# Splitting the last three key slabs of a decoder step into a high and a low part

## The chip, the cores and the metric

The kernel runs on the eight cores of one Trainium2 chip (trn2). Each core runs the same program on its own 128 prompt tokens and one of the eight sample sequences; the cores don't talk to each other. The metric is the device time in microseconds of the slowest core.

## The reference

One layer of a decoder, for 1024 prompt tokens and for 8 sequences of 4 new tokens each, with the same weights:

```python
h = x @ w_in + b_in                       # conv value | conv gate | pool input
u = a * sigmoid(g)
o_conv = silu(group_norm(causal depthwise conv of width 31 over u))
o_pool = (trailing means over 2/4/8/16 positions - p) @ pool_w * pool_scale
x = layer_norm(ALPHA * x + concat(o_conv, o_pool) @ w_out)
k, v = mem @ xk_w, mem @ xv_w             # prompt; 256 memory tokens, 4 heads x 256
x = layer_norm(ALPHA * x + softmax(x @ xq_w @ k.T / 16) @ v @ xo_w)
x = layer_norm(ALPHA * x + relu(x @ w1 + b1)**2 @ w2 + b2)
```

The model width is 1024 and the hidden width 4096. Outputs are x of both groups, k and v, and the last rows of the convolution's and the pooling's inputs. The change is in `mem @ xk_w`. Each core multiplies all 256 memory tokens.

## The kernel before

**Slabs.** All weights come as slabs of 128 x 1024 float32 (512 KB): twelve for the input (g, a, p), K0 to K7 for the keys, V0.0 to V0.3 and V1.0 for the values, E0 to E7 (w_out), V1.1 to V1.3, Q, XO, H and Y. SP issues the loads in this order (lines 398 to 420) into a ring of ten slots. A load waits until the slab before it in its slot is done with (`load`, line 370): for a slab that is split, until its low part is made, for another one until its product is over. So slab n waits for slab n - 10 in the first half of the program. Between the slabs SP also loads the memory tokens, constants, and, once K7's product is over (line 403), 1 MB of sample keys.

**Two ways to multiply.** A plain slab is multiplied as float32, each product being two matmuls on TensorE. A split slab is first copied by ScalarE into a rounded high part of type fp32r (`split_high`, line 876). VectorE then subtracts it from the slab for the low part (`split_low`, line 1223). Products with high and low parts together give the same precision. For most slabs the low part is a float16 scaled by 4096. For the V slabs (`VALUES`, line 72) it is an unscaled fp32r part that lies in one of three places (`V_LOWS = 3`, `v_low`), and the third slab before must be used up before a place is written again. The high parts and the scaled low parts have nine places (`SPLIT_SLOT`, lines 91 to 93): six of their own and three in room that the convolution's arrays leave. Places 6 and 7 are to be had once the taps are over.

**The memory tokens** are split as well: ScalarE makes the high part (line 923), VectorE the low part in two instructions (line 1334, semaphore `mem_low`). VectorE comes to it only when all taps of the convolution are done (`taps`, lines 1266 to 1333).

**The order on TensorE** (from line 447) is: g, a and p; K0 to K7 plain (lines 469 to 476); the means of GroupNorm (line 505), which need the finished convolution; V0.0 and V0.1 (`v_slab`, line 478, three products of 512 columns per block of 128); the pooling's map; the squares of GroupNorm; V0.2; the scale of GroupNorm (line 530, needs VectorE's reciprocal of line 1347); V0.3, V1.0, then E and the first LayerNorm. V1.1 to V1.3 come between that LayerNorm's products. The engines go through their instructions in program order and meet only by semaphores. K's lines:

```python
for j in range(NB):
    pe.wait_ge(*arrived(n))
    begin(name)
    for k in range(NB):
        ins = pe.matmul(ps(name)[:, 0:NMEM], block_of(slab_at(n), k), mem[:, k], ...)
    end(name, ins)
```

**ScalarE** evicts each K (`k_out_of`, line 900), and after some of them it makes high parts: `split_high((0, 0, 1, 2, 2, 1, 1, 1)[j])`, line 927. **VectorE** does, after the memory's low part, three low parts (line 1336), the centring of GroupNorm (line 1340), six low parts in a given order of kinds (line 1345), and the reciprocal (line 1347).

Of the kernel before, what the change touches and what calls it, by code (L numbers as in the profile page):

```python
# [19 lines left out]
NB = D // P  # L20
# [11 lines left out]
NMEM = 256  # L32
# [10 lines left out]
UP = 4096.0  # L43
# [14 lines left out]
SLABS = [f"{kind}{i}" for kind, i in IN_ORDER] + [f"K{j}" for j in range(NB)]  # L58
# [4 lines left out]
NSLAB = len(SLABS)  # L63
S_OF = {name: n for n, name in enumerate(SLABS)}


N_IN = len(IN_ORDER)
KV = [n for n, name in enumerate(SLABS) if name[0] in "KV"]

PLAIN_PAIRS = (0, 2, 4, 7, 10, 13)  # L70
PLAIN = [S_OF[name] for name in ("Q5", "XO7") + tuple(f"H{2 * pair + i}" for pair in PLAIN_PAIRS for i in range(2))]
VALUES = [n for n in KV if SLABS[n][0] == "V"]
SPLIT = [n for n in range(N_IN, NSLAB) if n not in PLAIN and SLABS[n][0] != "K"]
SCALED = [n for n in SPLIT if n not in VALUES]
V_LOWS = 3
RING = 10


# [9 lines left out]
SPLITS = 6  # L88
MORE_SPLITS = 3

FIRST_TURN = 13
SPLIT_SLOT = [i % (SPLITS + 2) for i in range(FIRST_TURN)]
SPLIT_SLOT += [(8, 5, 6, 7, 0, 1, 2, 3, 4)[(i - FIRST_TURN) % (SPLITS + MORE_SPLITS)] for i in range(FIRST_TURN, len(SPLIT))]

LAST_BY_POOL = 2

# [73 lines left out]
def decoder_step(nc, first_rows, memT, slabs, pool_w, params, consts, group_rows, dec_k, dec_v,  # L170
                 yT, v_out, states_out):
    f32, f32r, f16 = mybir.dt.float32, mybir.dt.float32r, mybir.dt.float16
    ALU = mybir.AluOpType
    ACT = mybir.ActivationFunctionType
# [64 lines left out]
    mem = at("mem", [P, NB, NMEM], f32, first)  # L239
    memr = at("mem_high_low", [P, NB, 2, NMEM], f32r, first + 8192)  # L240
    v_low = at("v_low", [P, V_LOWS, SLAB], f32r, first + 24576)
# [24 lines left out]
    def sem(name):  # L266
        if name not in sems:
            sems[name] = ctx.enter_context(nc.semaphore(name))
        return sems[name]
# [4 lines left out]
    def ps(name):  # L274
        return banks[:, BANK[name], :]
# [16 lines left out]
    def arrived(n):  # L292

        return sem(f"slab_in{SLOT[n]}"), 16 * SLOT[:n + 1].count(SLOT[n])

    def slab_at(n):

        if n == 0:
            return first_in[:, :, TX:]
        if SLOT[n] < RING:  # L300
            return ring[:, SLOT[n], :]
        if SLOT[n] in ONCE:
            return late_slots[:, ONCE.index(SLOT[n]), :]
        m = KV_SLOTS.index(SLOT[n])
        return kT[:, m * NB // 2:(m + 1) * NB // 2].rearrange("p j n -> p (j n)") if m < 2 else v[:, m - 2, :]

    def high_done(n):

        return sem("w_high_done"), SPLIT.index(n) + 1

    def low_done(n):

        if n in VALUES:
            return sem("v_low_done"), VALUES.index(n) + 1
        return sem("w_low_done"), SCALED.index(n) + 1

    def used(n):

        name = SLABS[n]
        kind, _, part = name.partition(".")  # L320
        if kind[0] == "V":
            if int(part) == NB // 2 - 1:
                return filled(kind + "1")
            return sem("v_slab_used"), (NB // 2 - 1) * int(kind[1]) + int(part) + 1
        if kind[0] == "Y":
            if int(part) == DOWN_PARTS - 1:
                return filled(kind)
            return sem("down_slab_used"), (DOWN_PARTS - 1) * int(kind[1]) + int(part) + 1
        return filled(name)

    def high_slot(n):
        slot = SPLIT_SLOT[SPLIT.index(n)]
        return w_high[:, slot, :] if slot < SPLITS else more_high[slot - SPLITS][:]

    def low_slot(n):
        if n in VALUES:
            return v_low[:, VALUES.index(n) % V_LOWS, :]
        slot = SPLIT_SLOT[SPLIT.index(n)]
        return w_low[:, slot, :] if slot < SPLITS else more_low[slot - SPLITS][:]

    def split_before(n):

        i = SPLIT.index(n)
        same = [m for m, slot in zip(SPLIT[:i], SPLIT_SLOT) if slot == SPLIT_SLOT[i]]
# [14 lines left out]
    def block_of(slab, k):  # L359
        return slab[:, k] if len(slab.shape) == 3 else slab[:, k * P:(k + 1) * P]  # L360
# [69 lines left out]
    def _(pe):  # L430
# [23 lines left out]
        for n, (kind, i) in enumerate(IN_ORDER):  # L454
            name = f"{kind}{i}"
# [5 lines left out]
            for k in range(NB):  # L461
                if n == 0:
                    x_arrived(k)
                ins = pe.matmul(ps(name)[:, lo:TX], block_of(slab_at(n), k), x[:, k, lo:TX], start=k == 0, stop=k == NB - 1)  # L464
# [4 lines left out]
        for j in range(NB):  # L469
            name = f"K{j}"  # L470
            n = S_OF[name]
            pe.wait_ge(*arrived(n))
            begin(name)
            for k in range(NB):
                ins = pe.matmul(ps(name)[:, 0:NMEM], block_of(slab_at(n), k), mem[:, k], start=k == 0, stop=k == NB - 1)  # L475
            end(name, ins)

        def v_slab(part, i):
# [30 lines left out]
        for g in range(PB):  # L509
            name, a = mixed_at(g)  # L510
# [3 lines left out]
            ins = pe.matmul(ps(name)[:, a:a + T], poolw[:, g], delta[:, g], start=True, stop=True)  # L514
# [4 lines left out]
        for i in range(CB):  # L519
            pe.wait_ge(sem("gn_squared"), i // 2 + 1)  # L520
            ins = pe.matmul(ps("GV")[0:GROUPS_OF_CONV, 0:T], to_groups[:, i], gn_sq[:, i], start=i == 0, stop=i == CB - 1)
# [4 lines left out]
        for i in range(CB):  # L526
            name, a = scaled_by(i)
            if a == 0:
                begin(name)
            ins = pe.matmul(ps(name)[:, a:a + T], from_groups[:, i], rstd[0:GROUPS_OF_CONV], start=True, stop=True)  # L530
# [217 lines left out]
        for j in range(NB):  # L748
            ins = pe.matmul(ps("DS")[0:HEADS * ST, 0:NMEM], qz[:, j], dk[:, j], start=j == 0, stop=j == NB - 1)
# [6 lines left out]
        for m in range(MB):  # L756
            n = HEADS * ST
            ins = pe.transpose(ps("DT")[:, m * n:(m + 1) * n], dprob[:, m * P:(m + 1) * P], ident[0:n, 0:n])
# [21 lines left out]
        for j in range(NB):  # L780
            if j % 4 == 0:
                pe.wait_ge(*freed(f"DO{j // 4}"))
            ins = pe.transpose(ps("DOT")[:, j * ST:(j + 1) * ST], sample_out[:, j * P:(j + 1) * P], ident[0:ST, 0:ST])
# [13 lines left out]
        for j in range(EARLY):  # L797
            n = S_OF[f"H{j}"]
            begin(f"H{j}")
            pe.wait_ge(*arrived(n))  # L800
            for k in range(NB):
# [4 lines left out]
                ins = pe.matmul(ps(f"H{j}")[:, 0:T + 2], block_of(slab_at(n), k), early[:, k], start=k == 0, stop=k == NB - 1)  # L806
            end(f"H{j}", ins)
        linears([f"H{j}" for j in range(EARLY, EARLY + TOGETHER)], set_b, range(NB), 1, ln_out(2), lambda k: xn[:, k])
        j = EARLY + TOGETHER
# [39 lines left out]
    def _(act):  # L849
# [26 lines left out]
        def split_high(count=1):  # L876

            for _ in range(count):
                n = highs.pop(0)
                act.wait_ge(*arrived(n))  # L880
                if split_before(n) is not None:
                    act.wait_ge(*used(split_before(n)))
                elif SPLIT_SLOT[SPLIT.index(n)] == SPLITS:

                    act.wait_ge(sem("carry_1"), 1)
                    act.wait_ge(sem("conv_done"), len(TAP_ORDER))
                    act.wait_ge(sem("delta_done"), 2 * PB)
                    act.wait_ge(sem("states_gathered"), 4)
                elif SPLIT_SLOT[SPLIT.index(n)] == SPLITS + MORE_SPLITS - 1:

                    act.wait_ge(sem("conv_mixed"), CB)
                    act.wait_ge(sem("conv_16"), CB)
                    act.wait_ge(sem("conv_split"), CB)
                act.activation(high_slot(n), slab_at(n), ACT.Copy, scale=1.0 if n in VALUES else UP).then_inc(sem("w_high_done"), 1)  # L894

        def split_highs_after(name):

# [25 lines left out]
            act.activation(memr[:, 4 * h:4 * h + 4, 0], mem[:, 4 * h:4 * h + 4], ACT.Copy).then_inc(sem("mem_high"), 1)  # L923
        for j in range(NB):
            k_out_of(j)
            split_high((0, 0, 1, 2, 2, 1, 1, 1)[j])

        act.wait_ge(*freed(f"K{NB - 1}"))
        gather("kT_out", kT[:, :, 0:MEM_OUT], NB)
# [3 lines left out]
        act.wait_ge(sem("gn_centred"), 2)  # L933
        for h in range(2):
            act.activation(gn_sq[:, 2 * h:2 * h + 2], gn[:, 2 * h:2 * h + 2], ACT.Square).then_inc(sem("gn_squared"), 1)
        split_high()
        for g in range(PB):
            name, a = mixed_at(g)
            act.wait_ge(*filled(name))
            mixed, scale = ps(name)[:, a:a + T], col("pool_scale", g)  # L940
# [110 lines left out]
        n = HEADS * ST  # L1051
# [162 lines left out]
    def _(dve):  # L1214
        tt, ts, stt = dve.tensor_tensor, dve.tensor_scalar, dve.scalar_tensor_tensor
# [7 lines left out]
        def split_low(count=1, of=SPLIT):  # L1223

            for _ in range(count):
                n = next(n for n in lows if n in of)
                lows.remove(n)
                dve.wait_ge(*high_done(n))
                if n in VALUES:
                    i = VALUES.index(n)  # L1230
                    if i >= V_LOWS:
                        dve.wait_ge(*used(VALUES[i - V_LOWS]))
                    tt(low_slot(n), slab_at(n), high_slot(n).bitcast(f32), ALU.subtract).then_inc(sem("v_low_done"), 1)
                    continue
                stt(low_slot(n), slab_at(n), UP, high_slot(n).bitcast(f32), ALU.mult, ALU.subtract)\  # L1235
                    .then_inc(sem("w_low_done"), 1)
# [95 lines left out]
        for h in range(2):  # L1332
            dve.wait_ge(sem("mem_high"), h + 1)
            tt(memr[:, 4 * h:4 * h + 4, 1], mem[:, 4 * h:4 * h + 4], memr[:, 4 * h:4 * h + 4, 0].bitcast(f32), ALU.subtract)\
                .then_inc(sem("mem_low"), 1)
        split_low(3)
        for name, a, n, to in (("GM", 0, TP, 0), ("GMs", C_COLS - ST, ST, TP)):
            dve.wait_ge(*filled(name))
            mean = ps(name)[:, 0:CB * n].rearrange("p (i n) -> p i n", i=CB)
# [1 line left out]
        dve.wait_ge(sem("gn_centred"), 2)  # L1341
        dve.sem_inc(*read("GM"))
        dve.sem_inc(*read("GMs"))
        for kind in (SCALED, VALUES, SCALED, VALUES, SCALED, SCALED):
            split_low(of=kind)
        dve.wait_ge(*freed("GV"))
        dve.reciprocal(rstd[0:GROUPS_OF_CONV], rstd[0:GROUPS_OF_CONV]).then_inc(sem("gn_rstd"), 1)
# [2 lines left out]
        for i in range(CB):  # L1350
            name, a = scaled_by(i)
# [138 lines left out]
        n = HEADS * ST  # L1490
# [182 lines left out]
```

## Time and profile before

| | us |
|---|---|
| three runs | 264.40, 282.85, 282.18 |
| their median | 282.18 |
| the profiled execution | 264.44 |
| span of its slowest core (core 1) | 262.7 |
| spans of its cores | 260.1 to 262.7 |
| TensorE busy on core 1 | 249.1 (95%) |
| VectorE busy | 209.7 (80%) |
| ScalarE busy | 153.6 (58%) |

The profile is of one execution. PE is TensorE, PEld its weight loads, DVE VectorE, ACT ScalarE, SP the engine that issues the loads. Times are microseconds from the start of the span. "bank" is an accumulator in PSUM. A plain float32 product shows as two MATMUL records. A matmul's recorded length overlaps with the next one's, so the pace of products is read from the time that many of them take together, or from the distance of their starts. A granted clock of 1.00 is 2.4 GHz, and 0.50 is 1.2 GHz.

### The profile page before, as it was taken

Reading aid. Unit: us, or ns where it says so; the run is one execution under the profiler, and the core shown is the slowest. Engines: PE = TensorE matmul, PEld = TensorE weight load, DVE = VectorE, ACT = ScalarE, POOL = GpSimd, SP = SyncE. Lnnn points to the kernel's source line nnn. Section 1 sums busy time; section 2 is a strip of 40 time slices with the busy share of each in tenths; the row PEclk is TensorE's granted clock in tenths of the full one; section 3 lists DMA queues with packets and bytes.
Section 4 is the critical chain, followed back from the end, with each engine's and each line's share of the span. In section 5 each row is a group of like instructions: output and inputs, shape, how many; then the busy total and the mean of one; then the engine's idle time right before and its main releaser. Section 6 shows DMA issues by size and latency. Waiting matters only on the chain.

```text
span 262.7 us, 5427 instructions; the slowest of 8 cores (260.1 to 262.7 us)
## 1 busy us (share of the span) xinstructions
PE 249.1 (95%) x2033; PEld 229.8 (87%) x2033; DVE 209.7 (80%) x449; ACT 153.6 (58%) x302; POOL 46.8 (18%) x78
## 2 busy tenths in 40 slices
PE   6799999999999999999999999999999999999960
PEld 5699998888878998897669999999999999999960
DVE  0159999996786899878756897998989799996635
ACT  0200152463699854896584569787997887766013
POOL 0000000000060303400021573121121001221323
PEclk9689999999999999999999999999999999999996
DMA  6999999844799997447889935886999999992002
GB/s 144 296 344 342 333 350 322 263 152 152 225 326 294 318 331 316 143 180 238 277 309 299 325 127 216 261 301 173 282 352 310 341 336 344 341 305 105 2 0 82
DMA packets 18665, 66.70 MB, mean 254 GB/s; under 512 B 2088, under 2 KB 2856, under 8 KB 18256
## 3 DMA queue, kind: packets, MB, share of 16 engines
q1 hardware_dynamic: 18496, 66.05, 76.3%
q8 instruction: 16, 0.26, 0.4%
q10 hardware_dynamic: 144, 0.32, 0.3%
q14 instruction: 9, 0.07, 0.1%
HBM read 65.37 MB, written 0.99 MB: 253 GB/s over the span
## 4 chain that ended last, share of the span: by engine, by line
PE 89%; DVE 4%; DMA 3%; issue 1%; ACT 1%; DVEq 0%; SPq 0%; ACTq 0%
PE bank L538 29%; PE bank L542 14%; PE bank L475 11%; PE bank L464 10%; PE bank L566 7%; DMA first_in<-first_rows_in 3%; PE bank L490 2%; PE bank L492 2%; PE bank L491 2%; PE bank L724 2%; PE bank L648 2%; PE bank L806 1%; PE bank L702 1%; PE bank L768 1%; PE bank L592 1%
## 5 line engine op out<-in xcount | busy, mean ns | idle before, releaser
L1235 DVE SCALAR_TENSOR_TENSOR w_low<-ring,w_high 128x1024 f16<-128x1024 f32 x58 | 72.3, 1277 | 4.8 <-ACT w_high L894 4.2
L894 ACT ACTIVATE w_high<-ring 128x1024 fp32r<-128x1024 f32 x66 | 67.1, 1049 | 10.7 <-DMA ring<-slabs_in 4.9
L538 PE MATMUL bank<-hidden,w_high 128*128 128x264 f32 x256 | 35.7, 290 | 0.0
L538 PE MATMUL bank<-tokens_b,w_high 128*128 128x264 f32 x216 | 34.6, 298 | 0.4 <-DVE tokens_b L1437 0.4
L538 PEld LDWEIGHTS bank<-hidden,w_high 128*128 128x128 f32 x256 | 32.3, 189 | 0.0
L1280 DVE SCALAR_TENSOR_TENSOR conv_sum<-conv_in,par,conv_sum 128x128 f32<-128x128 f32 x105 | 30.0, 355 | 0.0
L538 PEld LDWEIGHTS bank<-tokens_b,w_high 128*128 128x128 f32 x216 | 28.5, 189 | 1.1 <-issue 1.0
L475 PE MATMUL bank<-mem,ring 128*128 128x256 f32 x128 | 27.8, 379 | 0.0
L475 PEld LDWEIGHTS bank<-mem,ring 128*128 128x128 f32 x128 | 24.3, 190 | 3.3
L464 PEld LDWEIGHTS bank<-first_in,ring 128*128 128x128 f32 x176 | 25.6, 202 | 0.0
L464 PE MATMUL bank<-first_in,ring 128*128 128x162 f32 (+1 forms) x176 | 25.6, 310 | 0.0
L538 PE MATMUL bank<-tokens_a,w_high 128*128 128x264 f32 x120 | 19.2, 296 | 0.0
L542 PE MATMUL bank<-hidden,w_low 128*128 128x132 f16 x256 | 17.8, 221 | 0.0
L542 PE MATMUL bank<-tokens_b,w_low 128*128 128x132 f16 x216 | 16.1, 221 | 0.0
L538 PEld LDWEIGHTS bank<-tokens_a,w_high 128*128 128x128 f32 x120 | 15.9, 189 | 0.1
L542 PEld LDWEIGHTS bank<-hidden,w_low 128*128 128x128 f16 x256 | 14.9, 97 | 0.8
L982 ACT ACTIVATE squares<-z 128x132 f32<-128x132 f32 (+1 forms) x18 | 5.9, 350 | 16.5 <-DVE z L1376 11.3
L1166 POOL TENSOR_TENSOR tokens_a<-pool_delta,tokens_a 128x132 fp32r<-128x132 f32 x4 | 4.4, 1121 | 60.3 <-ACT pool_delta L942 60.3
L1156 POOL TENSOR_SCALAR hidden<-full_h 128x264 f16<-128x264 f32 x15 | 7.8, 517 | 35.8 <-DVE full_h L1577 35.8
L542 PEld LDWEIGHTS bank<-tokens_b,w_low 128*128 128x128 f16 x216 | 12.8, 97 | 0.9
L566 PE MATMUL bank<-normed,ring 128*128 128x132 f32 x112 | 13.4, 276 | 0.0
L566 PEld LDWEIGHTS bank<-normed,ring 128*128 128x128 f32 x112 | 13.1, 190 | 0.1
(171 smaller groups left out, 433.2 us busy)
## 6 DMA issues: line engine op xcount, KB each, us to landing
ring<-slabs_in SPq DMA_DIRECT2D x95, 512.0 KB, 10.7
kT<-slabs_in SPq DMA_DIRECT2D x8, 512.0 KB, 7.5
v<-slabs_in SPq DMA_DIRECT2D x8, 512.0 KB, 9.5
late_slabs<-slabs_in SPq DMA_DIRECT2D x4, 512.0 KB, 5.4
mem<-memT_in SPq DMA_DIRECT2D x1, 1024.0 KB, 14.5
sample_k<-dec_k_in SPq DMA_DIRECT2D x1, 1024.0 KB, 9.8
sample_v<-dec_v_in SPq DMA_DIRECT2D x1, 1024.0 KB, 6.0
first_in<-first_rows_in SPq DMA_DIRECT2D x2, 435.0 KB, 6.9
```

The source lines that it names most:

```text
L464: ins = pe.matmul(ps(name)[:, lo:TX], block_of(slab_at(n), k), x[:, k, lo:TX], start=k == 0, stop=k == NB - 1)
L475: ins = pe.matmul(ps(name)[:, 0:NMEM], block_of(slab_at(n), k), mem[:, k], start=k == 0, stop=k == NB - 1)
L490: pe.matmul(ps(name), high, high_slot(n)[:, columns], start=k == 0, stop=False)
L491: pe.matmul(ps(name), high, low_slot(n)[:, columns], start=False, stop=False)
L538: return pe.matmul(ps(name)[:, 0:2 * T], block_of(high_slot(n), k % NB), t[0][:, k].rearrange("p s n -> p (s n)"), start=start, stop=stop)
L542: return pe.matmul(ps(name)[:, 0:T], block_of(low_slot(n), k % NB), t[1][:, k], start=False, stop=False)
L566: ins = pe.matmul(ps(name)[:, 0:T], block_of(slab_at(n), k), plain(k), start=k == 0, stop=k == NB - 1)
L894: act.activation(high_slot(n), slab_at(n), ACT.Copy, scale=1.0 if n in VALUES else UP).then_inc(sem("w_high_done"), 1)
L982: act.activation(squares[:, both], z[:, both], ACT.Square).then_inc(sem(f"ln{n}_squared"), 1)
L1156: return pool.tensor_scalar(out, in_, MOST, -MOST, ALU.min, ALU.max)
L1235: stt(low_slot(n), slab_at(n), UP, high_slot(n).bitcast(f32), ALU.mult, ALU.subtract)\
L1280: ins = stt(out, moved, weight, out, ALU.mult, ALU.add)
```

## The change

K5, K6 and K7 become split slabs with an unscaled fp32r low part like V's. They take their turns in V's three places for low parts, ahead of V0.0. Each is multiplied in 24 products of 256 columns: 8 blocks by the high part with the memory's high and low part, then 8 blocks of the low part with the memory's high part. TensorE waits ahead of the first of these products for the slab's high part and for the memory's low part (`mem_low`, 2), and ahead of the last eight for the slab's low part. ScalarE makes the high parts of K5 and K6 behind K2's eviction, K7's and V0.0's behind K3's, and so on, and two instead of one behind GroupNorm's squares. VectorE makes five unscaled low parts behind the memory's, and seven instead of six behind the centring. The places of the high parts are renumbered for the three slabs more. The semaphore of the unscaled low parts has a new name.

```diff
-VALUES = [n for n in KV if SLABS[n][0] == "V"]
-SPLIT = [n for n in range(N_IN, NSLAB) if n not in PLAIN and SLABS[n][0] != "K"]
-SCALED = [n for n in SPLIT if n not in VALUES]
+FIRST_SPLIT_KEY = 5
+UNSCALED = [n for n in KV if n >= S_OF[f"K{FIRST_SPLIT_KEY}"]]
+SPLIT = [n for n in range(N_IN, NSLAB) if n not in PLAIN and (n not in KV or n in UNSCALED)]
+SCALED = [n for n in SPLIT if n not in UNSCALED]
 V_LOWS = 3
+FIRST_UNSCALED_LOWS = 5
...
-FIRST_TURN = 13
+FIRST_TURN = 16
 SPLIT_SLOT = [i % (SPLITS + 2) for i in range(FIRST_TURN)]
-SPLIT_SLOT += [(8, 5, 6, 7, 0, 1, 2, 3, 4)[(i - FIRST_TURN) % (SPLITS + MORE_SPLITS)] for i in range(FIRST_TURN, len(SPLIT))]
+SPLIT_SLOT += [(8, 0, 1, 2, 3, 4, 5, 6, 7)[(i - FIRST_TURN) % (SPLITS + MORE_SPLITS)] for i in range(FIRST_TURN, len(SPLIT))]
...
         for j in range(NB):
             name = f"K{j}"
             n = S_OF[name]
-            pe.wait_ge(*arrived(n))
             begin(name)
-            for k in range(NB):
-                ins = pe.matmul(ps(name)[:, 0:NMEM], block_of(slab_at(n), k), mem[:, k], start=k == 0, stop=k == NB - 1)
+            if n in UNSCALED:
+                pe.wait_ge(*high_done(n))
+                pe.wait_ge(sem("mem_low"), 2)
+                for k in range(NB):
+                    for h in range(2):
+                        pe.matmul(ps(name)[:, 0:NMEM], block_of(high_slot(n), k), memr[:, k, h], start=k + h == 0, stop=False)
+                pe.wait_ge(*low_done(n))
+                for k in range(NB):
+                    ins = pe.matmul(ps(name)[:, 0:NMEM], block_of(low_slot(n), k), memr[:, k, 0], start=False, stop=k == NB - 1)
+            else:
+                pe.wait_ge(*arrived(n))
+                for k in range(NB):
+                    ins = pe.matmul(ps(name)[:, 0:NMEM], block_of(slab_at(n), k), mem[:, k], start=k == 0, stop=k == NB - 1)
             end(name, ins)
...
         for j in range(NB):
             k_out_of(j)
-            split_high((0, 0, 1, 2, 2, 1, 1, 1)[j])
+            split_high((0, 0, 2, 2, 2, 2, 1, 1)[j])
...
-        split_high()
+        split_high(2)
         for g in range(PB):
...
-        split_low(3)
+        split_low(FIRST_UNSCALED_LOWS)
...
-        for kind in (SCALED, VALUES, SCALED, VALUES, SCALED, SCALED):
+        for kind in (SCALED, UNSCALED, UNSCALED, SCALED, UNSCALED, SCALED, SCALED):
             split_low(of=kind)
```

## Rows read from the trace of the kernel before

**Rows 1.** The spans and granted clocks by core.

```profile
core 1: 262.7 us, clock 0.978
core 3: 260.1 us, clock 0.993
```

**Rows 2.** The page's part 4: shares of the chain by engine.

```profile
PE 89%; DVE 4%; DMA 3%; issue 1%; ACT 1%; DVEq 0%; SPq 0%; ACTq 0%
```

**Rows 3.** The chain in order of time: start, length, what (K stage and means).

```profile
36.88 27.63 PE bank L475 x128
64.50 0.99 PE bank L505 x4
```

**Rows 4.** Timeline of ScalarE in the K stage: start, length, what, idle before.

```profile
47.55 1.05 ACT L894 ACTIVATE w_high<-ring 128x1024 fp32r<-128x1024 f32 x1
...
54.18 0.38 ACT L902 ACTIVATE kT<-bank 128x256 f32<-128x256 f32 x1 [1.18 <-PE bank L475]
...
57.63 0.38 ACT L902 ACTIVATE kT<-bank 128x256 f32<-128x256 f32 x1 [1.18 <-PE bank L475]
```

**Rows 5.** Timeline of VectorE from the last taps to GroupNorm's reciprocal.

```profile
57.17 2.37 DVE L1334 TENSOR_TENSOR mem_high_low<-mem,mem_high_low 128x1024 fp32r<-128x1024 f32 x2
59.44 3.51 DVE L1233 TENSOR_TENSOR v_low<-ring,w_high 128x1024 fp32r<-128x1024 f32 x3
65.40 0.77 DVE L1340 TENSOR_TENSOR gn_centred<-conv_sum,bank 128x512 f32<-128x512 f32 x2 [2.45 <-PE bank L505]
...
68.50 1.23 DVE L1233 TENSOR_TENSOR v_low<-ring,w_high 128x1024 fp32r<-128x1024 f32 x1 [0.85 <-PE bank L492]
...
71.30 1.23 DVE L1233 TENSOR_TENSOR v_low<-ring,w_high 128x1024 fp32r<-128x1024 f32 x1 [0.44 <-PE bank L492]
...
75.27 0.96 DVE L1347 RECIPROCAL rstd<-rstd 8x132 f32<-8x132 f32 x1
```

**Rows 6.** The chain: sixteen fp32r products with 264 columns.

```profile
172.74 2.00 PE bank L538 x16
```

**Rows 7.** Timeline of TensorE: two fp32r products of V with 512 columns.

```profile
65.66 0.39 PE L491 MATMUL bank<-v_low,mem_high_low 128*128 128x512 f32 x1
65.89 0.40 PE L492 MATMUL bank<-w_high,mem_high_low 128*128 128x512 f32 x1
```

**Rows 8.** Windows, core 1: length, PE busy (count), granted clock, DMA share, GB/s.

```profile
15.00:16.00 1.00, 1.00 (x8) 0.83 0.99 320
254.00:255.00 1.00, 0.01 (x1) 1.00 0.00 0
257.00:258.00 1.00, 0.00 (x0) 0.84 0.00 0
```

**Rows 9.** Windows, core 3, after its last product.

```profile
251.00:252.00 1.00, 0.49 (x5) 1.00 0.00 0
256.00:257.00 1.00, 0.00 (x0) 0.81 0.00 0
```

**Rows 10.** Timeline of TensorE on core 1: the first tokens' products.

```profile
7.16 1.09 PE L464 MATMUL bank<-first_in 128*128 128x162 f32 x6 [1.80 <-DMA first_in<-first_rows_in]
9.54 1.99 PE L464 MATMUL bank<-first_in 128*128 128x162 f32 x6 [1.30 <-DMA first_in<-first_rows_in]
```

**Rows 11.** The same timeline on core 0.

```profile
8.31 1.99 PE L464 MATMUL bank<-first_in 128*128 128x162 f32 x6 [1.06 <-DMA first_in<-first_rows_in]
```

**Rows 12.** Windows, core 0: the clock comes back.

```profile
11.00:12.00 1.00, 1.00 (x8) 0.78 0.96 344
```

**Rows 13.** Timeline of TensorE: the product of GroupNorm's scale.

```profile
76.28 1.16 PE L530 MATMUL bank<-rstd,from_groups 8*128 8x132 f32 x8 [0.21 <-DVE rstd L1347]
```

**Rows 14.** Windows, core 1: length, PE, PEld, DVE, ACT, POOL busy, clock, DMA, GB/s.

```profile
60.00:70.00 10.00, 10.00 (x45) 8.11 (x44) 6.45 (x8) 6.03 (x10) 0.00 (x0) 1.00 0.50 152
```

**Rows 15.** Line 894 (high parts): what ended ScalarE's waits: us, times.

```profile
  DMA ring<-slabs_in: 4.9, 6
```

More of the change, by code:

```diff
@@ L311, in low_done @@
     def low_done(n):
-        if n in VALUES:
-            return sem("v_low_done"), VALUES.index(n) + 1
+        if n in UNSCALED:
+            return sem("unscaled_low_done"), UNSCALED.index(n) + 1
         return sem("w_low_done"), SCALED.index(n) + 1
@@ L335, in low_slot @@
     def low_slot(n):
-        if n in VALUES:
-            return v_low[:, VALUES.index(n) % V_LOWS, :]
+        if n in UNSCALED:
+            return v_low[:, UNSCALED.index(n) % V_LOWS, :]
         slot = SPLIT_SLOT[SPLIT.index(n)]
@@ L471, in _ @@
             n = S_OF[name]
-            pe.wait_ge(*arrived(n))
             begin(name)
-            for k in range(NB):
-                ins = pe.matmul(ps(name)[:, 0:NMEM], block_of(slab_at(n), k), mem[:, k], start=k == 0, stop=k == NB - 1)
+            if n in UNSCALED:
+                pe.wait_ge(*high_done(n))
[10 more added lines that the diff above has]
+                    ins = pe.matmul(ps(name)[:, 0:NMEM], block_of(slab_at(n), k), mem[:, k], start=k == 0, stop=k == NB - 1)
             end(name, ins)
@@ L893, in split_high @@
                     act.wait_ge(sem("conv_split"), CB)
-                act.activation(high_slot(n), slab_at(n), ACT.Copy, scale=1.0 if n in VALUES else UP).then_inc(sem("w_high_done"), 1)
+                act.activation(high_slot(n), slab_at(n), ACT.Copy, scale=1.0 if n in UNSCALED else UP).then_inc(sem("w_high_done"), 1)
         def split_highs_after(name):
@@ L1228, in split_low @@
                 dve.wait_ge(*high_done(n))
-                if n in VALUES:
-                    i = VALUES.index(n)
+                if n in UNSCALED:
+                    i = UNSCALED.index(n)
                     if i >= V_LOWS:
-                        dve.wait_ge(*used(VALUES[i - V_LOWS]))
-                    tt(low_slot(n), slab_at(n), high_slot(n).bitcast(f32), ALU.subtract).then_inc(sem("v_low_done"), 1)
+                        dve.wait_ge(*used(UNSCALED[i - V_LOWS]))
+                    tt(low_slot(n), slab_at(n), high_slot(n).bitcast(f32), ALU.subtract).then_inc(sem("unscaled_low_done"), 1)
                     continue
```

## The prediction

> **What bounds the kernel now.** I read the spans by core first [rows 1]: core 1 ends last with 262.7 us, two and a half microseconds after the quickest, and every number below is of core 1 unless a core is named. Its own execution took 264.44 us, so 1.7 us lie around the span. The median of the three runs shown is 282.18 us, 17.7 us above; the sum is made against 264.44, and the forecast is for an execution like the profiled one. About 2% (5.3 us here, a mark at 269.7) is what a measurement of this kernel can tell from no change.
>
> The chain of waits comes second [rows 2, 3]: TensorE holds 89% of it, and the K stage is one unbroken piece from 36.88 to 64.51 us, 128 half-products, 27.63 / 8 = 3.45 us for each slab. GroupNorm's mean product follows directly. So TensorE is the bound there, and the reader is to see that nothing makes it wait. The reader should then see who is late beside it. ScalarE's evictions of K start when a slab's product is over [rows 4]: 54.18 us for K4, 57.63 for K5, so K5's product now starts at about 54.1. VectorE runs the convolution's taps without a break until 57.17 us and only then makes the low part of the memory tokens, which is ready at 57.17 + 2.37 = 59.54 us [rows 5]. Today nobody needs that part before the V slabs at 65.3.
>
> **Part 1, the wait: plus 5.4 us.** K5 now waits for its high part and for both halves of the memory's low part before its first product. The high part is no trouble: ScalarE may make K5's and K6's right after K2's eviction, where V0.0's starts at 47.55 today without waiting for a slab [rows 4], and K5 lies ahead of V0.0 in the queue. The memory's low part is trouble. Nothing of the change touches VectorE's order ahead of it, so it is still ready at 59.54, and TensorE stands from 54.1 to 59.55: 5.4 us. Behind the waiting product on TensorE's queue are K6, K7, the GroupNorm means, V0.0 and all that follows; for them wait ScalarE (evictions of K5 to K7), VectorE (centring) and SP (the sample keys' load). Nothing fills the gap, because TensorE goes in program order. Its bounds: 5.0 us if the last tap ends a little earlier, 5.7 with the semaphore and the first weight load.
>
> **Part 2, the products: minus 1.6 us.** A plain slab costs 3.45 us. A split slab has 8 x 3 = 24 products with 256 moving columns. The trace has no such product with 256, but two neighbours of the same type: 16 products with 264 columns take 2.00 us, 0.125 each [rows 6], and the V products with 512 columns start 0.23 us apart [rows 7]. On the line through the two, 256 columns cost 0.1215 us. That gives 24 x 0.1215 = 2.92 us, and 3 x (3.45 - 2.92) = 1.6 us for the three. Bounds: at 0.125 us the gain is 1.4; in proportion to the V products (0.1165 us) 2.0. I take the line's value, which lies next to the 264-column row.
>
> The Trainium skill (TensorE: Matmul & The Clock Gate, Back-to-back issue gap) puts the gap between products on a warm clock at the columns over 2.4 GHz and about 2.5 ns, as an estimate 0.109 us for 256 columns, so 2.6 us for a slab and a total 0.9 us lower than mine. For 264 columns that rule would say 0.1125 us, and the row has 0.125, so I keep to the row.
>
> **Part 3, the clock: plus 2.5 us.** A gap of 5.4 us in the middle of the kernel is new. At the end of the kernel, core 1's last product is over at 254.01 and its clock stands at full until 257.68 (0.84 of that microsecond is 0.68 us at full and 0.32 at half): it fell 3.7 us into the pause [rows 8]. The longest such stay that I saw among the eight cores is core 3's, 251.49 to 256.62, 5.1 us [rows 9]. The new gap is longer than that, so I expect the clock at half (1.2 GHz) on every core when K5 begins. What it costs is seen at the start of the kernel, where the clock fell in pauses for the first tokens: the same six half-products take 1.09 us before the fall and 1.99 after it [rows 10]. Core 0 resumed work at 8.31 and was back at full (2.4 GHz) at 11.44, after 3.1 us; core 1 resumed at 9.54 and was back at 15.34, after 5.8 us [rows 8, 10 to 12]. At half clock half of that is lost: 1.5 to 2.9 us. The last of eight cores sets the time, and it will be one with a long return, so I take 2.5.
>
> **Part 4, VectorE, ScalarE and the queue: 0.** VectorE makes three more low parts, 3.51 / 3 = 1.17 us each [rows 5]. K5's to K7's come where V0.0's to V0.2's are now, from 59.55 to 63.0, while K5's sixteen high products run. V0.0's and V0.1's then wait for K5's and K6's last products, because there are three places for such low parts; both still end before the means of GroupNorm. Behind the centring come seven low parts instead of six. The sixth-to-seventh costs 1.2 us, but the two waits for V products that stand there now, 0.85 and 0.44 us [rows 5], go, since V0.2's low part is made in them. From the centring to the end of the reciprocal VectorE thus still needs about the 10.8 us that it needs now (65.40 to 76.23), and TensorE's wait for it, 0.21 us [rows 13], stays: plus or minus 0.4. If that cover is gone, a low part costs 1.2 us on the path. ScalarE's three more high parts (1.05 us each [rows 4]) lie in the K stage, where it waits 1 to 3 us for each slab. On SP's queue the loads E2 to E4 wait for the low parts of K5 to K7 (about 60.7, 61.9 and 63.0) where they waited for products. The sample keys' load goes out with K7's product, some 6 us later, with E5 and all behind it. E7 waits for V0.2's low part, today done at 62.95, then at about 75. The transfers were busy for only half of 60 to 70 us [rows 14] and E4 no longer lies in the crowd behind K7, so I cost this at nothing; if a slab is late it is one transfer's 0.5 MB, 1.5 us at some 340 GB/s. Beyond E3 the places for split slabs repeat the old order, only renumbered.
>
> **The sum.** 5.4 - 1.6 + 2.5 = 6.3 us. 264.44 + 6.3 = 270.7 us, slower by 2.4%. After K7 no wait of TensorE is long enough to absorb that.
>
> **The rivals.**
> - The clock holds, or returns almost at once, on the core that ends last. For it: core 3's clock fell in no pause of its start (its mean of 0.993 [rows 1] is the fall at the end alone), and it stayed up 5.1 us after its last product [rows 9], only 0.3 less than the gap. Against it: each of the eight cores fell within 5.1 us at the end. 264.44 + 5.4 - 1.6 = 268.2, within 2%. Chance 0.20.
> - Not slower: the delay is absorbed after K7. The place is the path to GroupNorm's scale, which runs through VectorE for 4.9 us today (71.30 to 76.23 [rows 5]); had VectorE been the true bound, TensorE's late products would only fill its waits, and the whole would stay at 264.4 us. It decides if the product of the scale still starts at 76.3. Against it: its wait is only 0.21 us [rows 13], and the centring needs the mean, which comes after K7. Chance 0.04, half of it for something faster by over 2%.
> - The transfers take the lead: with E7's load 12 us later and the sample keys behind K7, one slab arrives late in the E or V1 products: 270.7 + 1.5 = 272.2. For it: only half of 60 to 70 us is used and the loads are pushed together. Against it: ScalarE waited for the ring's slabs 4.9 us in the whole run, six times [rows 15], none of them between 60 and 107 us. Chance 0.07.
> - Products with exactly 256 columns of this type run at the plain ones' pace (27.63 / 128 = 0.216 us [rows 3]): 24 x 0.216 = 5.2 us per slab, plus 5.2 us for three instead of minus 1.6: 277.5. For it only that the trace has no such size; 264 and 512 fall on one line. Chance 0.03.
> - The forecast, 0.66.
>
> **How the numbers follow.** The forecast's own range, with the clock's 1.5 to 2.9, the products' 1.4 to 2.0, the wait's 5.0 to 5.7 and VectorE's 0.4, is 269.0 to 272.0. The range of 8 in 10 takes in the holding clock (268.2) below and the late slab (272.2) above, with the spread between cores: 267.6 to 273.2. Slower by over 2% (above 269.7): most of the forecast (0.64), the late slab and the slow product, 0.74. Within 2%: the holding clock, the rest of the forecast and half of the absorbed delay, 0.24. Faster: 0.02.
>
> **What would show it.** Part 1: an idle stretch of TensorE before K5's first product, ended by VectorE's memory low part, about 5.4 us; under 3 us and the forecast is wrong. Part 2: K5 to K7 at 2.9 us each where the granted clock is 1.00. Part 3: the clock at 0.50 when K5 begins, for 3 to 6 us. Part 4: the mean product of GroupNorm about 6 us later than 64.5, and the product of the scale later than 76.28 by the same amount within 0.5 us; if the second is shifted by less, the delay is absorbed, and if the later stages are shifted by more, it is VectorE or the transfers.

## The result and the profile after

The changed kernel takes 270.3 us (median of eight runs) where the kernel before takes 264.5 (six runs), a ratio of 1.022 with a 95% interval of 1.0199 to 1.0241: slower by 2.2%. The profiled execution took 270.3 us too. The chip was in a slower state in some further runs, two of the three shown at the start among them, so 282.18 is not the figure to compare with; all medians and ratios from here on leave such runs out.

By core, the spans grew and the order changed: core 4 ends last now, and the rows of after are of core 4 unless a core is named.

```profile
core 0: 268.0 us, clock 0.977
core 1: 265.5 us, clock 0.981
core 3: 268.3 us, clock 0.968
core 4: 268.4 us, clock 0.968
```

The chain's shares (page, part 4; before in [rows 2]) show at once that something other than TensorE has come onto the path:

```profile
PE 70%; DVE 21%; DMA 3%; issue 3%; ACT 1%; DVEq 0%; SPq 0%; ACTq 0%
```

TensorE fell from 89 to 70%, and VectorE rose from 4 to 21%. The chain in order of time (start, length, what) shows where. What was one piece of 27.63 us on TensorE [rows 3] is now VectorE's taps, then the memory's low part, then the three split slabs:

```profile
49.54 8.14 DVE conv_sum L1292 x31
57.68 2.28 DVE mem_high_low L1346 x2
59.96 0.14 issue
60.09 3.65 PE bank L480 x16
63.75 0.96 PE bank L483 x8
64.71 1.87 PE bank L480 x16
```

TensorE's timeline (start, length, what, in brackets the idle time before and its releaser) has the wait itself, K5's slow products and the quick ones of K6, then the means and the product of GroupNorm's scale, which stood at 64.50 on the chain [rows 3] and at 76.28 [rows 13]:

```profile
60.09 3.65 PE L480 MATMUL bank<-mem_high_low,w_high 128*128 128x256 f32 x16 [5.52 <-DVE mem_high_low L1346]
63.58 1.13 PE L483 MATMUL bank<-mem_high_low,v_low 128*128 128x256 f32 x8
64.55 2.04 PE L480 MATMUL bank<-mem_high_low,w_high 128*128 128x256 f32 x16
66.42 1.12 PE L483 MATMUL bank<-mem_high_low,v_low 128*128 128x256 f32 x8
67.37 2.04 PE L480 MATMUL bank<-mem_high_low,w_high 128*128 128x256 f32 x16
...
70.20 1.15 PE L517 MATMUL bank<-conv_sum,con 128*128 128x512 f32 x4
...
82.16 1.16 PE L542 MATMUL bank<-rstd,from_groups 8*128 8x132 f32 x8 [0.24 <-DVE rstd L1359]
```

From the start of one slab to the next, K5 takes 64.55 - 60.09 = 4.46 us and K6 67.37 - 64.55 = 2.82. Counted the same way, K4 and the wait take 9.14 us where a plain slab takes 3.45, so the wait costs 5.69. The windows (length, busy with count, granted clock, DMA share, GB/s) give the reason for K5's length. The clock fell 2.1 us into the wait, stood at half (1.2 GHz) when K5 began, and was back at full (2.4 GHz) at 63.5:

```profile
54.00:55.00 1.00, 0.57 (x3) 1.00 0.15 57
...
56.00:57.00 1.00, 0.00 (x0) 0.83 0.68 233
...
60.00:61.00 1.00, 0.91 (x4) 0.50 0.00 0
...
63.00:64.00 1.00, 1.00 (x8) 0.75 0.95 381
```

VectorE's timeline stands against [rows 5]. Two new waits of 1.46 and 1.60 us, for K5's and K6's last products, lie ahead of the centring; behind it the waits of 0.85 and 0.44 us are gone, and the reciprocal starts 81.15 - 71.26 = 9.89 us after the centring, before it was 75.27 - 65.40 = 9.87:

```profile
57.60 2.35 DVE L1346 TENSOR_TENSOR mem_high_low<-mem,mem_high_low 128x1024 fp32r<-128x1024 f32 x2
59.87 3.48 DVE L1245 TENSOR_TENSOR v_low<-ring,w_high 128x1024 fp32r<-128x1024 f32 x3
64.82 1.23 DVE L1245 TENSOR_TENSOR v_low<-ring,w_high 128x1024 fp32r<-128x1024 f32 x1 [1.46 <-PE bank L483]
67.64 1.23 DVE L1245 TENSOR_TENSOR v_low<-ring,w_high 128x1024 fp32r<-128x1024 f32 x1 [1.60 <-PE bank L483]
71.26 0.77 DVE L1352 TENSOR_TENSOR gn_centred<-conv_sum,bank 128x512 f32<-128x512 f32 x2 [2.39 <-PE bank L517]
...
81.15 0.96 DVE L1359 RECIPROCAL rstd<-rstd 8x132 f32<-8x132 f32 x1
```

So the whole loss lies in one stage. I take three lengths from the first starts of the instructions on each core: from K0's first product to the first mean product (the K stage), from there to the product of the scale, and from there to the last shift product of the third LayerNorm. The numbers for every kernel of this study, over the eight cores:

```
                                     K stage: least to most, mean   to the scale   to the end
before                               27.6           27.6            11.9           177.2
after                                32.6 to 34.2   33.3            12.0           177.2
wait alone (all slabs plain)         34.7 to 36.1   35.2            11.9           177.1 to 177.3
after, clock kept                    31.0 to 31.7   31.5            12.0           177.2
K7 alone split                       27.0           27.0            11.9           177.2 to 177.3
K6 and K7 split                      28.7 to 30.1   28.9            11.9           177.2 to 177.3
after, memory's low part early       31.5 to 33.4   32.6            12.0           177.2 to 177.3
after, all low parts early           26.3 to 26.4   26.3            12.1           177.1 to 177.2
```

The K stage grew by 5.7 us on average, and the way behind it moved by less than 0.1. When a core comes to K0 differs by some 3 us between the cores, before (34.2 to 36.7) and after (33.9 to 37.1), but its mean is the same within 0.1 us (35.3 and 35.4). The measured difference is 270.3 - 264.5 = 5.8 us.

### The profile page after: what moved, and what is told of

The parts are those of the page before. It is cut to its first block, busy times and chain, and to the rows that moved or that the text cites. A ratio compares the mean times of both kernels' runs of the same rounds, so it can differ in the third digit from the quotient of the medians.

```text
span 268.4 us, 5487 instructions; the slowest of 8 cores (265.3 to 268.4 us)
## 1 busy us (share of the span) xinstructions
PE 249.1 (93%) x2057; PEld 230.6 (86%) x2057; DVE 212.9 (79%) x452; ACT 156.2 (58%) x305; POOL 46.1 (17%) x78
## 4 chain that ended last, share of the span: by engine, by line
PE 70%; DVE 21%; DMA 3%; issue 3%; ACT 1%; DVEq 0%; SPq 0%; ACTq 0%
PE bank L550 28%; PE bank L554 13%; DVE conv_sum L1292 10%; PE bank L578 7%; DMA first_in<-first_rows_in 3%; PE bank L480 3%; PE bank L466 2%; PE bank L736 2%; PE bank L660 1%; PE bank L818 1%; DVE w_low L1247 1%; PE bank L714 1%; DVE first_conv_part L1292 1%; PE bank L780 1%; PE bank L604 1%
## 5 line engine op out<-in xcount | busy, mean ns | idle before, releaser
L906 ACT ACTIVATE w_high<-ring 128x1024 fp32r<-128x1024 f32 x69 | 70.1, 1050 | 11.7 <-DMA ring<-slabs_in 6.6
L487 PE MATMUL bank<-mem,ring 128*128 128x256 f32 x80 | 17.4, 379 | 0.0
L487 PEld LDWEIGHTS bank<-mem,ring 128*128 128x128 f32 x80 | 15.1, 190 | 2.0
L1245 DVE TENSOR_TENSOR v_low<-ring,w_high 128x1024 fp32r<-128x1024 f32 x11 | 13.4, 1246 | 3.1 <-PE bank L483 3.1
L914 ACT ACTIVATE kT<-bank 128x256 f32<-128x256 f32 x8 | 3.1, 383 | 18.4 <-PE bank L483 9.9
## 6 DMA issues: line engine op xcount, KB each, us to landing
v<-slabs_in SPq DMA_DIRECT2D x8, 512.0 KB, 10.4
```

## The experiments

**The wait alone.** The kernel before with one line more; no slab more is split, so VectorE, ScalarE and the loads do nothing new.

```diff
             name = f"K{j}"
             n = S_OF[name]
+            if j == 5:
+                pe.wait_ge(sem("mem_low"), 2)
             pe.wait_ge(*arrived(n))
```

> The kernel before, with one wait more: TensorE waits for the memory's low part ahead of K5. All eight key slabs stay plain, and neither VectorE nor ScalarE nor a load does anything more. First theory (the wait and the clock that falls in it are the loss, the products a gain of 0.6 us a slab): a gap of 5.4 us before K5, the clock at 0.50 when K5 begins, and 264.7 + 5.4 + about 2 = 272.1 us (271.3 to 273.0), that is 1.5 us more than the changed kernel. Second theory (the loss is what the three split slabs add on VectorE, ScalarE and the queue of slabs, and later waits absorb the wait): within 1 us of the kernel before, 264.0 to 265.7.

Measured: 272.5 us, ratio 1.0298 (1.0271 to 1.0324). The gap is there, 4.7 us on core 7, the last one, and 5.1 to 5.5 on the others (core 7's timeline of TensorE, then its windows):

```profile
59.59 13.21 PE L477 MATMUL bank<-mem,ring 128*128 128x256 f32 x48 [4.71 <-DVE mem_high_low L1336]
```

```profile
60.00:61.00 1.00, 1.00 (x3) 0.50 0.00 0
...
64.00:65.00 1.00, 1.00 (x4) 0.58 0.00 0
```

The 48 records of K5 to K7 take 13.21 us where three plain slabs take 3 x 3.45 = 10.4: the clock was at half when they began and until 64.8. The wait is enough to make the kernel slower than the change does, and the second theory, that later waits absorb it, falls: the way to the scale and to the end is unchanged. The K stage here is 35.16 - 33.32 = 1.8 us longer than the changed kernel's, about what the split products give back.

**The clock kept.** The changed kernel with 41 unused products in the wait (`WK` is given K5's bank ahead of K5).

```diff
+FILLERS = 41
...
+GROUPS.insert(GROUPS.index(("K5", 1)), ("WK", 1))
...
+            if j == FIRST_SPLIT_KEY:
+                keep_clock("WK", tokens_r[0], FILLERS)
             begin(name)
```

> The changed kernel, with 41 products of 264 columns ahead of K5 that write into K5's bank and are not used (41 x 0.125 = 5.1 us), so that TensorE is at work through nearly the whole wait. First theory: the wait stays, the clock stays at 1.00, K5 takes 2.8 us like K6 and K7 and not 4.6, and 1.5 to 2.5 us come back: 268.6 us (268.0 to 269.1). Second theory: the clock costs nothing that counts, 270.0 to 271.0.

Measured: 269.4 us (267.7 to 269.5), ratio 1.0163 (1.0130 to 1.0196). Timeline of TensorE on core 6, the last, and one of its windows:

```profile
54.43 5.27 PE L452 MATMUL bank<-tokens_a 128*128 128x264 f32 x41
60.33 2.11 PE L484 MATMUL bank<-mem_high_low,w_high 128*128 128x256 f32 x16 [0.62 <-DVE mem_high_low L1350]
62.27 1.11 PE L487 MATMUL bank<-mem_high_low,v_low 128*128 128x256 f32 x8
63.22 2.04 PE L484 MATMUL bank<-mem_high_low,w_high 128*128 128x256 f32 x16
```

```profile
60.00:61.00 1.00, 0.67 (x6) 1.00 0.00 0
```

K5 takes 63.22 - 60.33 = 2.89 us with the clock at full. From K5's first product to the means the three slabs take 8.56 us in the mean of the cores instead of 10.47: the clock costs 1.9 us in the mean. The K stage takes 31.5 instead of 33.3. The time came down by less: the loss against the kernel before is 4.6 us instead of 5.8, and the time lies 0.3 above what the first theory expected. In the two profiles the stage of the last core is 31.5 us (core 6) against 33.05 (core 4), so the last core had only 1.5 to win. The interval ends just short of the changed kernel's (1.0199 to 1.0241), so the second theory, that the clock costs nothing that counts, falls; K5's length shows it more clearly than the four runs do.

**One and two slabs instead of three.** The constants and orders are renumbered for fewer slabs; for K7 alone:

```diff
-FIRST_SPLIT_KEY = 5
+FIRST_SPLIT_KEY = 7
...
-FIRST_UNSCALED_LOWS = 5
+FIRST_UNSCALED_LOWS = 4
...
-FIRST_TURN = 16
+FIRST_TURN = 14
...
-            split_high((0, 0, 2, 2, 2, 2, 1, 1)[j])
+            split_high((0, 0, 1, 2, 2, 1, 1, 1)[j])
...
-        for kind in (SCALED, UNSCALED, UNSCALED, SCALED, UNSCALED, SCALED, SCALED):
+        for kind in (SCALED, UNSCALED, SCALED, UNSCALED, SCALED, SCALED):
```

> The changed kernel with one split key slab instead of three, K7, and the places, turns and orders renumbered for one. First theory: TensorE comes to K7 at about 61 us of core 1's time, after the memory's low part (59.5) and K7's own (60.7): no wait, no fall of the clock, and K7 0.6 us shorter: 264.1 us (263.7 to 264.7). Second theory (each split slab costs its part of the 5.8 us): 266.6 us. Third theory (products with 256 columns are no cheaper in place): 264.7.

Measured: 264.5 us, ratio 0.9995 (0.9983 to 1.0006). No wait is left ahead of the split slab (timeline of TensorE, core 1):

```profile
61.20 2.24 PE L480 MATMUL bank<-mem_high_low,w_high 128*128 128x256 f32 x16
63.28 1.13 PE L483 MATMUL bank<-mem_high_low,v_low 128*128 128x256 f32 x8
64.24 1.15 PE L517 MATMUL bank<-conv_sum,con 128*128 128x512 f32 x4
```

The K stage is 0.6 us shorter on every core, as the first theory has it. In the whole time this gain can't be told from nothing (the interval ends at 0.17% faster, 0.45 us), so the time itself is inconclusive between the first and the third theory; the second, a part of the loss for each slab, is out. The slowest core's span is 0.45 us shorter (262.5 us in the median of nine runs, 262.95 in 18 of the kernel before), but the time around the span is 2.0 us instead of 1.8; why that grew is open.

> The same with two split key slabs, K6 and K7. First theory: TensorE comes to K6 at 57.6 and waits 1.9 us to 59.5; two slabs save 1.2. Kept clock: 264.7 + 1.9 - 1.2 = 265.4 us; where the clock falls in the short gap it is up to 2.5 us more. I expect 265.4 (264.8 to 267.0). Second theory (each split slab costs its part): 268.6 us.

Measured for two slabs: 267.0 us, ratio 1.0078 (1.0056 to 1.0099). That is the upper end of what the first theory allows, and the second (268.6) is out. Timeline of TensorE on core 4, then the windows of core 7, where alone of the eight the clock fell:

```profile
59.27 2.11 PE L480 MATMUL bank<-mem_high_low,w_high 128*128 128x256 f32 x16 [2.06 <-DVE mem_high_low L1346]
```

```profile
57.00:58.00 1.00, 0.37 (x3) 1.00 0.54 147
58.00:59.00 1.00, 1.00 (x10) 0.94 0.69 262
59.00:60.00 1.00, 1.00 (x7) 0.50 0.29 90
```

The wait is 2.06 us and the clock stayed at full on seven cores: their K stage is 1.05 us longer than before. From start to start the wait is 2.24 us (K5 to K6 5.69 instead of 3.45), and K6 and K7 take 2.90 and 2.83: 2.24 - 0.55 - 0.62 = 1.07. Core 7 lost 1.4 us more (30.1). It had come to K0 early, at 34.8 us, so it was not the last core, and this profiled run was the quickest, 265.3 us. The others lie up to 267.6, as they would if a late core meets the fall in them; no trace shows that.

**The memory's low part early.** In the changed kernel VectorE makes it ahead of the last 31 taps; the slabs' low parts stay where they are.

```diff
-        taps(len(TAP_ORDER))
         for h in range(2):
             dve.wait_ge(sem("mem_high"), h + 1)
...
+        taps(len(TAP_ORDER))
         split_low(FIRST_UNSCALED_LOWS)
```

> The changed kernel; VectorE makes the memory's low part ahead of its last 31 taps instead of behind them, and the low parts of K5 to K7 stay behind the taps. First theory, now with VectorE as what is short (whatever comes first there, K5's low part is ready only when taps, memory and low part are all done, 60.7 us of core 1's time): K5's high products run at once, then TensorE waits 4 to 4.6 us for K5's low part, the clock falls again, and the stage from K0 to the means takes 30.8 us with a kept clock and about 32.5 with one that falls (27.6 before, 33.3 with the change): 268 to 270 us. Second theory (the place of the memory's low part alone is the cause): no wait of over 1 us, 26 us for the stage and 263.0 us.

Measured: 270.7 us (270.1 to 270.9), ratio 1.0216 (1.0185 to 1.0248). Timeline of TensorE on core 4, the last, then its windows:

```profile
54.46 2.21 PE L480 MATMUL bank<-mem_high_low,w_high 128*128 128x256 f32 x16
61.39 2.08 PE L483 MATMUL bank<-mem_high_low,v_low 128*128 128x256 f32 x8 [4.72 <-DVE v_low L1245]
63.27 3.62 PE L480 MATMUL bank<-mem_high_low,w_high 128*128 128x256 f32 x16
```

```profile
60.00:61.00 1.00, 0.00 (x0) 0.72 0.00 0
...
67.00:68.00 1.00, 1.00 (x9) 0.87 0.59 229
```

K5's high products run at once, and the wait moves behind them: 4.72 us, now for K5's low part, and the clock falls in it all the same, here from 60.4 to 67.3 us. The K stage took 32.6 in the mean, as expected; the whole time came out up to 1 us above what I had expected. The profiled execution shows why the mean gain of 0.7 us did not count in it: the two cores that came late to K0 (cores 3 and 4, at 37.0 and 37.4 us) took 33.4 and 33.3 for the stage, no less than the last core of the changed kernel (33.05). The stages well below that, 31.5 to 32.5, are those of four cores that ended some 3 us earlier. Moving the semaphore alone thus gains nothing that can be measured: VectorE's work ahead of K5's last product is what is short.

**All low parts early.** The memory's low part and those of K5 to K7 come ahead of the last 31 taps. The high parts' places are renumbered, so that V0.3 and V1.0 take those of K5 and K6 and need not wait for the taps. Not shown below: ScalarE makes one high part in the K stage less and one behind GroupNorm's squares more, and one of VectorE's scaled low parts moves behind the product of the scale.

```diff
-SPLIT_SLOT = [i % (SPLITS + 2) for i in range(FIRST_TURN)]
+SPLIT_SLOT = [0, 1, 2, 3, 4, 5, 0, 1, 2, 6, 7, 3, 4, 5, 0, 1]
...
-        taps(len(TAP_ORDER))
         for h in range(2):
             dve.wait_ge(sem("mem_high"), h + 1)
...
-        split_low(FIRST_UNSCALED_LOWS)
+        split_low(3)
+        taps(len(TAP_ORDER))
+        split_low()
...
-        for kind in (SCALED, UNSCALED, UNSCALED, SCALED, UNSCALED, SCALED, SCALED):
+        for kind in (UNSCALED, SCALED, UNSCALED, UNSCALED, SCALED, UNSCALED, SCALED):
```

> The changed kernel; VectorE makes the memory's low part and the low parts of K5 to K7 ahead of its last 31 taps; V0.0's low part follows the taps, V0.1's the centring, E3's the scale. The places of the high parts are renumbered, so that V0.3 and V1.0 don't wait for the taps. First theory: no wait within K5 to K7, no fall of the clock, 2.83 us a slab; the means wait for the last tap, which ends after the same work of VectorE as the third low part did, at 63.0 us of core 1's time against 64.3 for the means before. So the stage takes 26.3 us where it took 27.6, and the whole 263.5 us (262.8 to 264.4), unless VectorE's longer row behind the centring takes it back. Second theory (three split slabs cost in VectorE's and ScalarE's work whatever their place): 267 us or more.

Measured: 263.7 us, ratio 0.9962 (0.9946 to 0.9978), 1.0 us or 0.4% faster and the only kernel of this study whose interval lies below the one before. Timelines on core 0, TensorE and then VectorE:

```profile
54.12 2.24 PE L480 MATMUL bank<-mem_high_low,w_high 128*128 128x256 f32 x16
56.19 1.12 PE L483 MATMUL bank<-mem_high_low,v_low 128*128 128x256 f32 x8
57.15 2.05 PE L480 MATMUL bank<-mem_high_low,w_high 128*128 128x256 f32 x16
...
63.37 1.22 PE L517 MATMUL bank<-conv_sum,con 128*128 128x512 f32 x4 [0.41 <-issue]
```

```profile
49.36 2.35 DVE L1345 TENSOR_TENSOR mem_high_low<-mem,mem_high_low 128x1024 fp32r<-128x1024 f32 x2
51.63 3.49 DVE L1245 TENSOR_TENSOR v_low<-ring,w_high 128x1024 fp32r<-128x1024 f32 x3
55.04 8.23 DVE L1292 SCALAR_TENSOR_TENSOR conv_sum<-conv_in,par,conv_sum 128x128 f32<-128x128 f32 x31
```

There is no wait ahead of or within K5 to K7. The means begin at 63.37, right after the last tap (55.04 + 8.23 = 63.27), with a gap of 0.41 us; on all eight cores they begin 0.10 us after it. TensorE and VectorE now come to this point nearly together, which is why three slabs gain 1.3 us of the stage and not the whole 1.8. The same three low and high parts are made as in the changed kernel, so their work is not what cost 5.8 us. The order on VectorE was.

## Why the prediction came out as it did

The forecast was 270.7 us, 6.3 us over the profiled execution's 264.44; measured were 270.3, 5.8 us over the median before. The sign, the place and the wait were those of the text. The forecast gave 0.74 to a loss of over 2%, and the interval (1.0199 to 1.0241) reaches just below that mark, so that the loss can't be told from 2%. One step failed, that the last core would be one with a long return of the clock, which made part 3's 2.5 us too much. Part 2's term was mis-sized by a misread row, and part 1's by 0.2 us.

- *Part 1, the wait (5.4 us):* TensorE idles 5.52 us on the last core, for the instruction named. From start to start the wait is 5.69 there and 5.6 in the mean, within the bounds of 5.0 to 5.7. The other side of it, that TensorE has no work to fill the gap and nothing behind absorbs it, is shown by the wait alone, which cost 7.7 us, the fall of the clock in it included, with nothing else changed.
- *Part 2, the products (minus 1.6 us):* mis-sized. A split slab takes 2.82 us, 0.1175 us for a product, not 0.1215. With the clock kept, the three slabs take 8.56 us instead of 10.36: a gain of 1.8. The failure lies in the reading of [rows 6]: 2.00 us is a piece of the chain that runs to the recorded end of its last product, and recorded lengths overlap. From start to start the same products with 264 columns are (174.33 - 172.75) / 13 = 0.1215 us apart, by chance the figure that the forecast had for 256 columns (two moments of TensorE's timeline before, core 1; each row begins with the earlier of two products then under way, and the second row's is thirteen products on):

```profile
172.75 0.41 PE L538 MATMUL bank<-tokens_b,w_high 128*128 128x264 f32 x2
...
174.33 0.41 PE L538 MATMUL bank<-tokens_b,w_high 128*128 128x264 f32 x2
```

The line through that and the V products [rows 7] gives 0.118 us for 256 columns, as measured. The Trainium skill (TensorE: Matmul & The Clock Gate, Back-to-back issue gap) gives the gap of an isolated product on a warm clock as the columns over 2.4 GHz and 2.5 ns, as an estimate 0.109 us for 256 columns; the measured 0.1175 lies above it, and decides.

- *Part 3, the clock (2.5 us):* 1.9 in the mean of the cores, by the clock kept; by core 1.5 to 2.8, as the bounds of 1.5 to 2.9 had it. What failed is the sentence that the last core would be one with a long return. The clock returned late on core 0, which lost about 2.7 us (K5 took 5.26 us, and K6 3.10), yet the last one is core 4 with 1.6 lost in K5: it came to K0 at 37.1 us, core 0 at 35.4, so the late start decided and not the long return.
- *Part 4, VectorE, ScalarE and the loads (0):* held. The waits that were to go went, the new ones lie where the text put them, and the way from the means to the scale is 12.0 us where it was 11.9. TensorE waited for no slab.
- *The rivals:* the clock held on no core in the changed kernel. The absorbed delay, the late slab and the slow product are excluded by the unchanged stages behind and by K6's 2.82 us.

In the sum, in the means of the cores, 5.6 - 1.8 + 1.9 = 5.7 us, as measured in the stage. The wait that was 0.2 too short and the gain that was 0.2 too small cancel by luck; what is left of the forecast's excess is the clock's 0.6.

The Trainium skill (TensorE: Matmul & The Clock Gate, HAM oscillation — how this bites in real kernels) describes bursts of products that begin on a half clock because the engine stood waiting for data before each; there it waits for transfers, here for VectorE. The traces of the changed kernel agree: 0.50 at the start of K5 on all eight cores, behind waits of 4.8 to 5.7 us.

## What to carry to other kernels

Before a cheaper form of work is put on the engine that bounds a stage, look at when its extra operands are ready: here they came 5.5 us late for an engine that had waited for nothing, and the same change became a small gain, 1.0 us, when they were made ahead of work needed only at the stage's end. A wait that a change makes costs more than its length when the clock falls in it, here 1.5 to 2.8 us more. And the pace of products is to be read from start to start: a piece of the chain made 264 columns look 3% slower than they are.

## What the runs showed of the hardware that was not expected

The clock fell at very different times after TensorE's last product: 2.1 us on core 4 and 5.3 on core 6 in the same execution of the changed kernel (53.69 to 58.99 by core 6's windows, below). In waits of 2 us with two split slabs it fell on one core of eight, and there only at 58.9, when TensorE had been back at work since 57.63 (the windows of core 7 above).

```profile
53.00:54.00 1.00, 0.69 (x4) 1.00 0.47 188
...
58.00:59.00 1.00, 0.00 (x0) 0.99 0.00 0
```

Products of type fp32r with 256 columns start 0.1175 us apart, those with 264 columns 0.1215 (rows of part 2 above): 3% fewer columns, 3% less time. Their pace follows the columns between these two sizes.
